# Gate products spread over all four dilated heads, all in one PSUM bank, with the samples' rows passing through the other bank in two steps

**Profiler page.** How to read it: one execution, slowest core, us unless ns; L and a number is a source line. 1 busy time by engine, 2 the same in 40 slices (tenths; PEclk the granted TensorE clock), 3 DMA queues, 4 the chain that set the end, 5 groups by cost and what they waited for, 6 DMA issues and landing times. The chain is left out here.

```text
span 1413.8 us, 17528 instructions; the slowest of 8 cores (1403.7 to 1413.8 us)
## 1 busy us (share of the span) xinstructions
PE 1313.9 (93%) x6970; PEld 1117.6 (79%) x6970; DVE 673.6 (48%) x1019; ACT 476.9 (34%) x841; POOL 171.5 (12%) x192
## 2 busy tenths in 40 slices
PE   4899999999999999999999777899997998978997
PEld 3688878778888888888887666688997786978997
DVE  4623333334342424142567673644343674466874
ACT  4312111111111111111146553433233452466773
POOL 0400000000110000000004462000003341120100
PEclk9999999999999999999999897999999695688999
DMA  6212033333461111111122432211125554455882
GB/s 194 51 45 58 32 72 70 66 70 69 93 175 45 45 45 54 36 60 44 61 90 76 134 60 85 68 62 53 33 88 167 173 169 152 133 183 178 285 261 82
DMA packets 49484, 138.42 MB, mean 98 GB/s; under 512 B 10075, under 2 KB 17933, under 8 KB 49331
## 3 DMA queue, kind: packets, MB, share of 16 engines
q1 hardware_dynamic: 31136, 109.07, 24.3%
q0 software_dynamic: 9696, 20.06, 7.2%
q10 hardware_dynamic: 8572, 8.16, 2.5%
HBM read 130.17 MB, written 9.75 MB: 99 GB/s over the span
## 5 line engine op out<-in xcount | busy, mean ns | idle before, releaser
L598 DVE TENSOR_TENSOR w_lo<-w_raw,w_hi 128x1024 fp32r<-128x1024 f32 (+1 forms) x209 | 262.2, 1261 | 198.9 <-ACT w_hi L592 197.3
L633 PE MATMUL ps<-h,w_hi 128*128 128x512 f32 (+3 forms) x864 | 341.3, 395 | 7.3 <-POOL h L707 5.4
L634 PE MATMUL ps<-h,w_hi 128*128 128x512 f32 (+3 forms) x864 | 339.3, 393 | 0.0
L635 PE MATMUL ps<-h,w_lo 128*128 128x512 f32 (+3 forms) x864 | 337.3, 390 | 0.0
L592 ACT ACTIVATE w_hi<-w_raw 128x1024 fp32r<-128x1024 f32 (+1 forms) x209 | 215.8, 1042 | 193.4 <-PE ps L635 176.8
L633 PEld LDWEIGHTS ps<-h,w_hi 128*128 128x128 f32 x864 | 164.2, 190 | 46.5 <-issue 8.1
L635 PEld LDWEIGHTS ps<-h,w_lo 128*128 128x128 f32 x864 | 164.5, 190 | 35.7
L634 PEld LDWEIGHTS ps<-h,w_hi 128*128 128x128 f32 x864 | 164.2, 190 | 35.0
L633 PE MATMUL ps<-u_hi,w_hi 128*128 128x512 f32 x352 | 138.6, 394 | 0.2 <-issue 0.2
L634 PE MATMUL ps<-u_lo,w_hi 128*128 128x512 f32 x352 | 137.5, 391 | 0.0
L635 PE MATMUL ps<-u_hi,w_lo 128*128 128x512 f32 x352 | 137.5, 391 | 0.0
(11 more groups left out here) (325 smaller groups left out, 1925.6 us busy)
## 6 DMA issues: line engine op xcount, KB each, us to landing
w_raw<-w_chunks SPq DMA_DIRECT2D x201, 512.0 KB, 4.4
acc<-x_t ACTq DMA_DIRECT2D x4, 1024.0 KB, 15.2
x_quarter<-x_t POOLq DMA_DIRECT2D x4, 1024.0 KB, 17.3
bias_rows<-bias_row POOLq DMA_DIRECT2D x3, 1024.0 KB, 45.2
w_raw<-w_chunks SPq DMA_DIRECT2D x8, 384.0 KB, 4.8
bias<-bias_rows POOLq DMA_DIRECT2D x8, 256.0 KB, 5.3
cache_rows<-cache_b ACTq DMA_DIRECT2D x4, 384.0 KB, 4.6
bias<-bias_rows POOLq DMA_DIRECT2D x8, 160.0 KB, 4.6
```

The source lines that it names most:

```text
L598: dve.tensor_tensor(lo_of[at][:, 0:w], raw_of[raw][:, 0:w], hi_of[at][:, 0:w].bitcast(F32), ALU.subtract).then_inc(w_lo_done, 1)
L633: pe.matmul(out, hi[:, n, :], r_hi, start=(n == 0), stop=False)
L634: pe.matmul(out, hi[:, n, :], r_lo, start=False, stop=False)
L635: last = pe.matmul(out, lo[:, n, :], r_hi, start=False, stop=(n == tiles - 1))
```

**Old kernel.**

- time, median of 3 runs: 1414.0 us (1413.37 to 1416.77)
- the profiled execution: time, span of its slowest core: 1415.56 us, 1413.8 us
- spans of the eight cores: 1403.7 to 1413.8 us
- TensorE busy, mean granted clock (core 0): 1313.9 us (93%), 0.945
- VectorE, ScalarE, GpSimd busy: 673.6, 476.9, 171.5 us
- dilated stage on core 0: head 0 begins, merge begins: about 1119 us, 1227.4 us

**Reference program.**

```python
qa, ka, va, logf, qb, kb, vb, ga, gb = in_projection(h, p['w_in'], p['b_f'])
o_a = fox_prompt(qa, ka, va, logf)                 # or fox_sample, with paged caches
for g, (window, dil) in enumerate(DIL_PAIRS):      # (128, 1), (512, 4), (2048, 16)
    parts.append(dilated_prompt(qb[:, :, hs], kb[:, :, hs], vb[:, :, hs], ...))
o_b = combine_groups(parts, x.dtype)
# x += post_norm((sigmoid(ga)*(o_a @ w_proj_a) + sigmoid(gb)*(o_b @ w_proj_b)) @ w_out)

def fox_sample(q, k_new, v_new, logf_new, cache_k, cache_v, cache_logf, page_table):
    c_past = jnp.cumsum(lf_past, axis=1)
    s_past = jnp.einsum('bqhd,bkhd->bhqk', q, k_past) + (c_new_t[..., :, None] - c_past_t[:, :, None, :])
    p = jax.nn.softmax(jnp.concatenate([s_past, s_new], axis=-1), axis=-1)
    o = jnp.einsum('bhqk,bkhd->bqhd', p[..., :n_past], v_past) + ...
```

**Modification.** The fourteen gate products are placed at five parts of head 0, four each of heads 1 and 2, and one or two parts of head 3, all in PSUM bank 0, one after another. The samples' rows use bank 1 alone: first the forgetting head's past scores and the cumulated log-forgets (head 2, part 0), then, after ScalarE has emptied them, the new tokens' and the dilated rows (a new step, head 2, part 2); the transposes back use bank 1 as well. The sigmoids move from head 3's start to its last part, the sample value products from parts 0 and 3 to 2 and 4. The raw weight chunks behind the gates go to the old ring slots first, without waiting for the gates, and the new slots wait for the last gate product.

```diff
@@ schedule
-    fill = {(h, part): [gates[2 + 7 * h + n]] for h in range(2) for n, part in enumerate((0, 1, 2, 3, 5, 6, 7))}
+    at_parts = [(0, 1), (0, 3), (0, 5), (0, 7), (1, 0), (1, 3), (1, 5), (1, 7), (2, 0), (2, 3), (2, 5), (2, 7), (3, 0), (3, 1)]
+    fill = {at: [gates[2 + n]] for n, at in enumerate(at_parts)}
     after = {(0, 0): [("sample_products", 0)], (0, 4): [("sample_keys", 0)], (0, 7): [("sample_next", 1)],
              (1, 2): [("sample_products", 1)], (1, 4): [("sample_keys", 1)], (1, 6): [("sample_load", b) for b in range(NB)],
-             (2, 1): [("sample_rows", 0)], (2, 4): [("sample_rows", 1)], (2, 5): [("sample_exps",)],
-             (2, 7): [("sample_rows", 2)], (3, 0): [("sample_values", 0), ("sigmoids",)],
-             (3, 3): [("sample_values", 1)]}
+             (2, 0): [("sample_rows", 0)], (2, 2): [("sample_rows_b",)], (2, 4): [("sample_rows", 1)],
+             (2, 5): [("sample_exps",)], (2, 7): [("sample_rows", 2)], (3, 2): [("sample_values", 0)],
+             (3, 4): [("sample_values", 1)], (3, 7): [("sigmoids",)]}
@@ plan
-        bank = turn % (2 if narrow else 8)
+        bank = 0 if step[0] == "gates" else turn % (2 if narrow else 8)
@@
+LAST_IN_1 = [one for step, one in PRODUCTS.items() if step[0] == "query" and one.bank == 1][-1]
-RAW_SLOTS, SPLIT_SLOTS = Slots(MORE_RAW, True), Slots(MORE_SPLIT, False)
+RAW_SLOTS, SPLIT_SLOTS = Slots(MORE_RAW, False), Slots(MORE_SPLIT, False)
@@ pe_sample_rows
             if n == 0:
-                pe.wait_ge(emptied["dve"], PRODUCTS["gates", 2 * KD - 1].empty)
-                pe.wait_ge(s_new, 1)
+                pe.wait_ge(emptied[LAST_IN_1.who], LAST_IN_1.empty)
                 pe.wait_ge(s_rows, 1)
                 for pg in range(NPAGE):
-                    pe.transpose(ps[0:RA, 0, 256 + pg * P:256 + (pg + 1) * P], s_a[:, pg, :, :].rearrange(FLAT), ident[:, :])
+                    pe.transpose(ps[0:RA, 1, 256 + pg * P:256 + (pg + 1) * P], s_a[:, pg, :, :].rearrange(FLAT), ident[:, :])
...
+            elif n == 1:
+
+                pe.wait_ge(s_ev, 1)
+                pe.wait_ge(s_new, 1)
                 pe.transpose(ps[0:RA, 1, 3 * (P + NB):3 * (P + NB) + NB], sn_a[:, :, :].rearrange(FLAT), ident[0:NB, 0:NB])
                 for g in range(3):
                     pe.transpose(ps[0:RB, 1, g * P:(g + 1) * P], s_b[:, g, :, :].rearrange(FLAT), ident[:, :])
...
@@ act_sample_rows
                 act.wait_ge(s_mm, 1)
-                act.activation(row_a[:, 0:256], ps[0:RA, 0, 256:512], ACT.Copy)
+                act.activation(row_a[:, 0:256], ps[0:RA, 1, 256:512], ACT.Copy)
+                act.activation(crow[:, :], ps[0:RA, 1, 0:256], ACT.Copy).then_inc(s_ev, 1)
+            elif n == 1:
+                act.wait_ge(s_mm, 2)
                 act.activation(row_a[:, 256:], ps[0:RA, 1, 3 * (P + NB):3 * (P + NB) + NB], ACT.Copy)
-                act.activation(crow[:, :], ps[0:RA, 0, 0:256], ACT.Copy)
                 act.activation(row_b[:, :], ps[0:RB, 1, 0:3 * (P + NB)], ACT.Copy).then_inc(s_ev, 1)
...
@@ the loads of weight chunks (SyncE)
-                if n == WIDE_FROM:
+                if n == WIDE_FROM + RING:
                     sp.wait_ge(mm_done, PRODUCTS["gates", 2 * KD - 1].n + 1)
                     sp.wait_ge(sc_read, HPG * len(DCHUNKS))
```

More of the change, by code:

```diff
@@ L1246, in pe_sample_rows @@
             if n == 0:
-                pe.wait_ge(emptied["dve"], PRODUCTS["gates", 2 * KD - 1].empty)
-                pe.wait_ge(s_new, 1)
+                pe.wait_ge(emptied[LAST_IN_1.who], LAST_IN_1.empty)
                 pe.wait_ge(s_rows, 1)
                 for pg in range(NPAGE):
-                    pe.transpose(ps[0:RA, 0, 256 + pg * P:256 + (pg + 1) * P], s_a[:, pg, :, :].rearrange(FLAT), ident[:, :])
+                    pe.transpose(ps[0:RA, 1, 256 + pg * P:256 + (pg + 1) * P], s_a[:, pg, :, :].rearrange(FLAT), ident[:, :])
+                pe.wait_ge(lfp_in, 16 * NB * NPAGE)
+                pe.wait_ge(up_in, 16)
+                lfr = [lfp[:, pg, :, :].rearrange(FLAT) for pg in range(NPAGE)]
+                pe.matmul(ps[0:RA, 1, 0:P], lfr[0], upto[:, :], start=True, stop=True)
+                pe.matmul(ps[0:RA, 1, P:2 * P], lfr[0], ones[:, :], start=True, stop=False)
+                pe.matmul(ps[0:RA, 1, P:2 * P], lfr[1], upto[:, :], start=False, stop=True).then_inc(s_mm, 1)
+            elif n == 1:
+                pe.wait_ge(s_ev, 1)
+                pe.wait_ge(s_new, 1)
                 pe.transpose(ps[0:RA, 1, 3 * (P + NB):3 * (P + NB) + NB], sn_a[:, :, :].rearrange(FLAT), ident[0:NB, 0:NB])
@@ L1255, in pe_sample_rows @@
                     pe.transpose(ps[0:RB, 1, g * P:(g + 1) * P], s_b[:, g, :, :].rearrange(FLAT), ident[:, :])
[L1256 to L1264, removed]
+                    last = pe.transpose(ps[0:RB, 1, 3 * P + g * NB:3 * P + (g + 1) * NB], sn_b[:, g, :, :].rearrange(FLAT),
+                                        ident[0:NB, 0:NB])
+                last.then_inc(s_mm, 1)
             elif n == 2:
@@ L1269, in pe_sample_rows @@
                 for pg in range(NPAGE):
-                    pe.transpose(ps[:, 0, pg * RA:(pg + 1) * RA], row_a[:, pg * P:(pg + 1) * P], i_a)
-                pe.transpose(ps[0:NB, 0, 256:256 + RA], row_a[:, NPAGE * P:], i_a)
+                    pe.transpose(ps[:, 1, pg * RA:(pg + 1) * RA], row_a[:, pg * P:(pg + 1) * P], i_a)
+                pe.transpose(ps[0:NB, 1, 256:256 + RA], row_a[:, NPAGE * P:], i_a)
                 for g in range(3):
-                    pe.transpose(ps[:, 0, P + g * RB:P + (g + 1) * RB], row_b[:, g * P:(g + 1) * P], i_b)
-                    last = pe.transpose(ps[0:NB, 0, 320 + g * RB:320 + (g + 1) * RB],
+                    pe.transpose(ps[:, 1, P + g * RB:P + (g + 1) * RB], row_b[:, g * P:(g + 1) * P], i_b)
+                    last = pe.transpose(ps[0:NB, 1, 320 + g * RB:320 + (g + 1) * RB],
                                         row_b[:, 3 * P + g * NB:3 * P + (g + 1) * NB], i_b)
@@ L1323, in act_sample_rows @@
                 act.wait_ge(s_mm, 1)
-                act.activation(row_a[:, 0:256], ps[0:RA, 0, 256:512], ACT.Copy)
+                act.activation(row_a[:, 0:256], ps[0:RA, 1, 256:512], ACT.Copy)
+                act.activation(crow[:, :], ps[0:RA, 1, 0:256], ACT.Copy).then_inc(s_ev, 1)
+            elif n == 1:
+                act.wait_ge(s_mm, 2)
                 act.activation(row_a[:, 256:], ps[0:RA, 1, 3 * (P + NB):3 * (P + NB) + NB], ACT.Copy)
-                act.activation(crow[:, :], ps[0:RA, 0, 0:256], ACT.Copy)
                 act.activation(row_b[:, :], ps[0:RB, 1, 0:3 * (P + NB)], ACT.Copy).then_inc(s_ev, 1)
-            elif n == 1:
+            elif n == 2:
                 act.wait_ge(s_rows, 2)
@@ L1333, in act_sample_rows @@
             else:
[L1334 to L1338, removed]
+                act.wait_ge(s_mm, 3)
+                act.activation(p_a[:, :, :, :].rearrange("p g b h -> p (g b h)"), ps[:, 1, 0:NPAGE * RA], ACT.Copy)
+                act.activation(p_b[:, :, :, :].rearrange("p g b h -> p (g b h)"), ps[:, 1, P:P + 3 * RB], ACT.Copy)
+                act.activation(pn_a[:, :, :].rearrange("p b h -> p (b h)"), ps[0:NB, 1, 256:256 + RA], ACT.Copy)
+                act.activation(pn_b[:, :, :, :].rearrange("p g b h -> p (g b h)"), ps[0:NB, 1, 320:320 + 3 * RB],
                                ACT.Copy).then_inc(p_ready, 1)
@@ L1386, in dve_sample_rows @@
             if n == 1:
-                dve.wait_ge(s_ev, 1)
-                dve.wait_ge(s_mm, 1)
+                dve.wait_ge(s_ev, 2)
+                dve.wait_ge(s_mm, 2)
                 dve.wait_ge(lf_new_in, 16)
@@ L1400, in dve_sample_rows @@
             elif n == 2:
-                dve.wait_ge(s_ev, 3)
+                dve.wait_ge(s_ev, 4)
                 dve.reciprocal(cols[:, 5:6], cols[:, 3:4])
@@ L1709, in _ @@
                 elif kind == "sample_rows" and step[1] != 1:
-                    act_sample_rows(act, step[1])
+                    act_sample_rows(act, 3 if step[1] else 0)
+                elif kind == "sample_rows_b":
+                    act_sample_rows(act, 1)
                 elif kind == "sample_exps":
-                    act_sample_rows(act, 1)
+                    act_sample_rows(act, 2)
                 elif kind == "sample_load":
@@ L2072, in _ @@
                     pe_sample_tokens(pe)
-                elif kind == "sample_rows":
+                elif kind == "sample_rows" and step[1] != 1:
                     pe_sample_rows(pe, step[1])
+                elif kind == "sample_rows_b":
+                    pe_sample_rows(pe, 1)
                 elif kind == "sample_values":
```

**Forecast.** TensorE, paced by its granted clock, was taken to bound the dilated stage. The terms -10 (heads 0 and 1), -5 (head 2), +4 (head 3) and +3.4 (sigmoids) gave -7.6, about 1405.5 us, range 1395 to 1421.

**After the run.** New time over old: 1.0151, so slower.

The kernel became slower: 1435.42 us median (lowest 1433.87) against 1416.93 us for the kernel before (lowest 1412.29), a ratio of 1.0151, with a 95% interval of 1.0111 to 1.0191.

A forecast was written before the change was run, and what follows sets the result against it.

The forecast's parts named there:

- The premise: Dilated stage: TensorE bounds it and the granted clock sets its pace, dropping after a 2.27 us wait of a gate product.
- Heads 0 and 1 lose gates, 10 us: Heads 0 and 1 of the dilated stage: five to six gate products fewer, at about 1.9 us each, save 10 us.
- Head 2 gains 5 us by holding the high clock: Head 2: four gates added keep TensorE dense at full clock, about 21 us instead of 26.4, a gain of 5.
- The late sigmoids: Head 3's last part: sigmoids directly ahead of the copies the merge waits for add 3.4 us to the path.
- The gates in head 3: Head 3: two gates placed early, still at high clock, add 4 us; nothing gained behind them, clock falling as before.
- The small wait of VectorE for GpSimd between the key products: Between the two samples' key products: with less time there, VectorE may wait 1 to 2 us for GpSimd.
- The prediction's strongest rival: Heads 0 to 2: sparse gates drop the clock to 0.50, about +13, 1427 us; chance of slower 0.21.

**Why the prediction was wrong.**

The prediction was 1405.5 us, a gain, and the kernel took 1435.4 us, outside of the range of 1395 to 1421.

**The main cause was left out of the sum.** With all gates in one PSUM bank, the second gate product, ahead of head 0, waits 3.15 us until VectorE has emptied the bank of the first; VectorE has the softmax scaling of head 0 and a weight split in front of that. The prediction's sum had nothing for it. The wait falls just where TensorE's clock comes back from 0.50 to 1.00 in the kernel before, at 1117.0 us, and it leaves the engine at half clock until 1131.5 us, well into head 0. Moving this one gate to the other bank, with all else as changed, took the ratio from 1.0151 to 1.0021, and the median span of the eight cores from 1430.0 to 1413.8 us: 16.2 us of the 23.7 us by which it had grown. The same wait put alone into the kernel before cost 1.06% (0.56 to 1.55), 17.0 us of median span against the profiled execution of the kernel before and 12.2 us against its comparable executions on the same chip. So a wait of 3.2 us cost four to five times its length. That the wait is the cause is shown. Of the 15.0 us by which the stage of the slowest core became shorter without it, 8.2 us lie ahead of and in head 0, where the clock comes back late; 5.2 us lie in head 1, behind another wait that stayed as it was, and how they come about stays open.

**The premise was right, and it was used in one place only.** The prediction said that the granted clock sets the pace of the stage, and that the clock fell behind a 2.27 us wait of a gate for its bank; in the trace it is 1.00 up to that wait and 0.50 behind it. The prediction didn't ask where the change makes a new wait of this kind. The diff shows it: one bank for all gates, and two gates back to back in the schedule ahead of head 0.

The Trainium skill, "TensorE: Matmul & The Clock Gate", section "A second HAM failure mode: psum-queue depth-cycling", describes a kernel that cycled through PSUM banks and lost throughput because brief idle times between groups of matmuls kept moving the clock between its two levels. The trace agrees: behind the waits of 3.15 and 2.28 us of gates for their bank the gate product runs at half clock (3.67 us instead of 2.0), and behind the one of 2.27 us the clock falls within the product (2.32 us).

**"Heads 0 and 1 lose gates, 10 us": wrong sign as it stood, oversized without the wait.** Six gates left these heads, three each. In the kernel after they took 2.9 us more together (27.0 + 30.2 against 25.4 + 28.9). With the second gate in the other bank they took 5.7 us less (23.6 + 25.0). The step that failed is the assumption that the clock in these heads stays near 1.00: with the gates thinned out it fell to 0.90 and 0.84. Each head's last gate waits 2.27 us for the bank there, where the slowest core of the kernel before waited 1.50 us in head 0 and its clock stayed at 1.00.

**"Head 2 gains 5 us by holding the high clock": wrong.** Its clock did rise, from 0.50 to 0.78, but it took 30.3 us instead of 26.5, and 31.5 us with the second gate in the other bank. In both, the head's last gate ran at half clock (3.70 us), behind a wait of 3.6 us for the samples' softmax rows, where 1.7 us stood before; with the second gate in the other bank the head's first gate ran at half clock as well. Forecast were 21 us, as if all of it ran at full clock.

So the spread gained nothing even without the first wait: with the late sigmoids in both, the packed gates in two banks gave 1.0008 and 1414.2 us of median span, the spread ones with their second gate in the other bank 1.0021 and 1413.8 us. What heads 0 and 1 gave (5.7 us), head 2 took (5.0 us), and the whole stage took 117.0 us against 114.2 before. The clock's low stretches were moved, not removed. This doesn't show that spreading by itself is neutral: in every kernel with spread gates the third and all later ones shared one bank, and spread gates that alternate between two banks in heads 0 and 1, where the samples don't need the second bank yet, were not run.

**The late sigmoids: right.** Forecast 3.4 us on the path; TensorE's wait ahead of the merge went from 1.61 to 4.96 us, and with the second gate in the other bank, moving them back to head 3's part 2 took 3.9 us off the median span. The gates in head 3 were forecast at +4 us; head 3 with both took 3.5 us more than before where the second gate had its own bank (31.5 against 28.0), about what the sigmoids alone add, so the gates seem to have been made up for by a higher clock there (0.72 instead of 0.56). The clock fell at 1220.5 us of the kernel after, where the samples' value products, 2 columns wide, begin; "as before", as the prediction put it, is not so, since in the kernel before the clock had been low since 1168 us.

**The small wait of VectorE for GpSimd between the key products (1 to 2 us) did not come**: no such wait stands in the list of waits of the stage.

**The prediction's strongest rival had the sign right, by another road.** It said 1427 us: gates at every other part are too sparse, so the clock falls in head 1 or 2 and stays at 0.50. That isn't what happened: packed gates in the one bank were also 1.10% slower (0.75 to 1.44), and in the kernel after the clock came back in every head. Sparse work may have a share: with each spread gate product done twice, 27 us of added work at full clock cost 8.3 us of median span, at a clock of 0.82 over the stage instead of 0.67. But the waits of the last gates of heads 0 and 1 became shorter in that run too (1.5 us instead of 2.3), so the share isn't measured.

One more thing stays open. With the 3.15 us wait put alone into the kernel before, it was followed by none to three gates at half clock in head 0, by core, and these runs don't tell why. The Trainium skill, "TensorE: Matmul & The Clock Gate", section "What's actually happening", says that the number of matmuls that run at the low clock varies between runs of one kernel with the phase at its start. The trace shows a variation of this kind between the cores of one execution, and no run here shows its reason.

**What to carry to other kernels.**

Before a bank (or any buffer) is given to one user only, list the places where two of its products follow each other, and look in the timeline of the engine that empties it at what stands ahead of that emptying. Where the wait falls in the stretch that brings TensorE's clock back, price it at several times its length, by the rows of a stretch at either clock; then look for the cheapest separation, here one product in another bank. When work is only moved from a fast stretch to a slow one, count the lengths of both, since the low stretch may move with the gap that it leaves.

**What was not expected of the hardware.**

One wait of 3.15 to 3.25 us of TensorE, placed where its clock was about to come back, cost 12 to 17 us: 16.2 us of median span where it was taken out of the kernel after, and 17.0 us (12.2 us over the comparable executions on the same chip) where it was put into the kernel before. With the gates packed, all in one bank instead of two, it was 1428.1 - 1414.2 = 13.9 us, but there the one bank adds waits at other gates too. And 27 us of redundant dense matmuls, at full clock, cost 8.3 us; with them the mean granted clock of the stage was 0.82 instead of 0.67, and two of its waits were shorter. A busy TensorE doesn't mean a full clock: from 1170 to 1190 us of the kernel before it was busy for 20.0 of 20.0 us at a granted clock of 0.50.
